# Eighty adaLN tiles on ScalarE's queue instead of SyncE's, in a two-layer decoder trunk on eight cores

### What is the reference?

```python
c_act = jax.nn.silu(c)
for l in range(DEPTH):
    mod = (c_act @ ada_w[l] + ada_b[l])[:, None, :]
    sh1, sc1, g1, sh2, sc2, g2 = jnp.split(mod, 6, axis=-1)
    h = rms_norm(x, norm1_w[l]) * (1 + sc1) + sh1
    proj = h @ w_in[l]
    q, k, v, z, gates = jnp.split(proj, [Q_END, K_END, V_END, Z_END], axis=-1)
    ...                                     # rope, windowed attention, spatial gating
    merged = gate_a * (y_sgu @ proj_a[l]) + gate_b * (y_attn @ proj_b[l])
    x = x + g1 * (merged @ w_out[l])
    h2 = rms_norm(x, norm2_w[l]) * (1 + sc2) + sh2
    x = x + g2 * conv_ffn(h2, ffn_w_gate[l], ffn_w_up[l], ffn_conv_w[l], ffn_conv_b[l], ffn_w_down[l])
return rms_norm(x, final_norm_w)
```

### What does the change do?

The 80 later tiles leave SyncE's program. ScalarE issues them, on its own queue, at the end of its work with a user of blocks: with block b the tiles whose dots go with block b + 3. VectorE does those dots while it stands with block b + 1. The wait for a free place in the ring of 7 moves from SyncE to ScalarE with them. SyncE issues the first 16 tiles, the weight blocks and the other inputs, in the order they had.

```diff
@@ trunk_kernel
-    tile_load = []
-    for used in tiles:
-        b = max(used - LO_AHEAD - 2, 0)
-        while w_after[b + 1] is None or w_after[b + 1] <= used - LO_AHEAD - 2:
-            b += 1
-        tile_load.append(b)
@@ block.sync, for each block b
-                for t in range(ADA_TILES):
-                    if tile_load[t] == b:
-
-                        if t >= ADA_RING:
-                            sp.wait_ge(ada_sum, t - ADA_RING + 1)
-                        sp.dma_start(ADA[:, t % ADA_RING], ada[t]).then_inc(ada_loaded[t % ADA_RING], 16)
                 if w_after[b] is not None:
                     sp.wait_ge(w_done, w_after[b] + 1)
@@ block.scalar
+            def ada_load(used):
+                for t in range(ADA_TILES):
+                    if tiles[t] == used:
+                        if t >= ADA_RING:
+                            act.wait_ge(ada_sum, t - ADA_RING + 1)
+                        act.dma_start(ADA[:, t % ADA_RING], ada[t]).then_inc(ada_loaded[t % ADA_RING], 16)
+
...
             A(COS[:], COS[:], ACT.Sin).then_inc(sine_ready, 1)
+            for b in range(LO_AHEAD + 1):
+                ada_load(b)
             last, older = None, None
             for u in users + [None]:
...
                     if 0 <= w - 3 < UNITS[u.l]:
                         attn_out(u.l, w - 3)
+                for b in u.blocks if u is not None else []:
+                    ada_load(b + LO_AHEAD + 1)
                 last, older = u, last
```

### What did one profiled run look like?

How to read it: one execution, slowest core, us unless ns; L and a number is a source line. 1 busy time by engine, 2 the same in 40 slices (tenths; PEclk the granted TensorE clock), 3 DMA queues, 4 the chain that set the end, 5 groups by cost and what they waited for, 6 DMA issues and landing times.

```text
span 694.1 us, 14617 instructions; the slowest of 8 cores (689.0 to 694.1 us)
## 1 busy us (share of the span) xinstructions
PE 578.7 (83%) x6220; PEld 548.0 (79%) x6220; DVE 416.7 (60%) x891; ACT 235.9 (34%) x484; POOL 77.0 (11%) x65
## 2 busy tenths in 40 slices
PE   0229999289999999939999999987979777598796
PEld 0129999278889999939999999987977667588695
DVE  0998766978665646587888888877235401232112
ACT  1256123023332200237666764366142310122211
POOL 3940305502100000000000000001051000000000
PEclk9759999689999999969999999998999989889999
DMA  7998999997468999944666679999699999979991
GB/s 242 318 338 298 339 319 340 334 327 257 178 245 284 313 311 342 342 164 169 213 227 242 221 225 302 339 329 277 233 287 328 340 360 322 339 247 326 341 342 72
DMA packets 36097, 197.39 MB, mean 284 GB/s; under 512 B 5056, under 2 KB 5440, under 8 KB 19520
## 3 DMA queue, kind: packets, MB, share of 16 engines
q1 hardware_dynamic: 36032, 196.45, 84.2%
HBM read 196.18 MB, written 0.26 MB: 283 GB/s over the span
## 4 chain that ended last, share of the span: by engine, by line
PE 68%; DMA 16%; issue 6%; DVE 5%; SPq 4%; ACT 1%; ACTq 0%; DVEq 0%
PE PS L648 28%; PE PS L628 15%; DMA ADA<-ada 14%; PE PS L629 7%; PE PS L666 6%; PE PS L574 3%; SPq L504 2%; DMA WS<-weights 2%; DVE ADA L971 2%; PE PS L601 1%; PE PS L745 1%; PE PS L585 1%; PE PS L732 1%; PE PS L734 1%; PE PS L733 1%
## 5 line engine op out<-in xcount | busy, mean ns | idle before, releaser
L648 PE MATMUL PS<-HF,WS 128*64 128x66 f32 (+1 forms) x2240 | 155.5, 257 | 18.4 <-issue 14.8
L648 PEld LDWEIGHTS PS<-HF,WS 128*64 128x64 f32 (+1 forms) x2240 | 146.6, 158 | 30.2 <-issue 28.3
L971 DVE CUSTOM_DVE_ANT_0 ADA<-ADA,COND 128x1024 f32<-128x1024 f32 x80 | 107.0, 1363 | 25.8 <-DMA ADA<-ada 25.6
L790 ACT ACTIVATE WH<-WS 128x2048 fp32r<-128x2048 f32 (+1 forms) x44 | 82.2, 1873 | 87.4 <-DMA WS<-weights 86.7
L628 PE MATMUL PS<-H,WH 128*128 128x392 f32 x352 | 105.1, 370 | 4.2 <-DVE H L1033 4.2
L961 DVE TENSOR_TENSOR WL<-WS,WH 128x2048 fp32r<-128x2048 f32 (+1 forms) x44 | 98.1, 2234 | 0.1
L629 PE MATMUL PS<-H,WL 128*128 128x196 f32 x352 | 90.1, 256 | 0.0
L628 PEld LDWEIGHTS PS<-H,WH 128*128 128x128 f32 x352 | 67.7, 192 | 4.6 <-issue 4.6
L629 PEld LDWEIGHTS PS<-H,WL 128*128 128x128 f32 x352 | 68.9, 196 | 0.0
L1301 POOL TENSOR_TENSOR MWM<-MIXW,CST 128x256 f32<-128x256 f32 (+4 forms) x24 | 17.7, 763 | 380.2 <-DMA MIXW<-mixw 319.4
L888 ACT ACTIVATE SM<-SM,NMX 128x257 f32<-128x257 f32 (+2 forms) x48 | 22.5, 469 | 109.4 <-DVE NMX L1226 109.4
(11 more groups left out here) (139 smaller groups left out, 890.3 us busy)
## 6 DMA issues: line engine op xcount, KB each, us to landing
WS<-weights SPq DMA_DIRECT2D x126, 1024.0 KB, 10.2
ADA<-ada SPq DMA_DIRECT2D x96, 512.0 KB, 13.9
WS<-weights SPq DMA_DIRECT2D x8, 768.0 KB, 14.8
LN<-ln SPq DMA_DIRECT2D x2, 1024.0 KB, 14.2
X<-x SPq DMA_DIRECT2D x1, 1296.0 KB, 12.4
MIXW<-mixw SPq DMA_DIRECT2D x2, 512.0 KB, 18.7
MIXB<-mixb SPq DMA_DIRECT2D x1, 784.0 KB, 23.1
CST<-consts SPq DMA_DIRECT2D x1, 768.0 KB, 24.6
```

The source lines that it names most:

```text
L648: ins = mm(PS[p0:p0 + width, 2 * u.slot + j, 0:n], WS[w_slot[b]][:, k, c:c + width], src[:, done + k, c0:c0 + n], start=done + k == 0, sto ...
L790: A(WH[:, piece(b), 0:kt], WS[w_slot[b]][:, 0:kt], ACT.Copy).then_inc(w_hi, 1)
L971: v.tensor_tensor_reduce(tile, tile, COND[:], 1.0, 0.0, ALU.mult, ALU.add, accum_out=ADA_SUM[:, n:n + 1]).then_inc(ada_sum, 1)
```

### How long did it take before?

| | |
|---|---|
| time, median of 3 | 717.66 us (702.41 to 722.83) |
| profiled execution, its time | 695.92 us |
| its span on the slowest core | 694.1 us (689.0 to 694.1 over the cores) |
| TensorE busy | 578.7 us, 83% |
| VectorE busy | 416.7 us, 60% |
| ScalarE busy | 235.9 us, 34% |
| HBM read | 196.18 MB, 283 GB/s over the span |
| chain that ended last | TensorE 68%, DMA 16% (ADA<-ada 14%), issue 6%, VectorE 5% |

### What was predicted before the run?

It took the full DMA (95 to 140 us) as the bound where the adaLN tiles are used, up to about 300 us. Terms +4 + 2 - 4 gave +2 us; it predicted 716 us, range 699 to 733.

### Faster or slower?

The edit cost 7.6% of the run time.

The kernel with the change takes 757.45 us (median of 5, 750.96 to 763.61) against 704.88 us before: 1.076 of the time before, 95% interval 1.069 to 1.084. In every run of the change four to eight of the cores, in pairs, show a mean clock of about 0.88 where the others show 0.92, and the slowest core is one of the former. The cores near 0.92 need 724 to 737 us.

A forecast was written before the change was run, and what follows sets the result against it.

The forecast's parts named there:

- its own sum: Whole kernel: the prediction's terms, +4 + 2 - 4, come to +2 us.
- The wait for Q: Up to about 140 us: weights running ahead delay VectorE's tiles, so TensorE's 15.2 us wait grows by some 4 us.
- the half: Share of the 6 to 12 us of weight transfer put before tiles that was expected to show in TensorE's wait.
- the full DMA: From 95 to 140 us, share 1.00, 334 to 339 GB/s: SyncE's 45.6 us behind dots cost no bandwidth.
- After 300 us no tiles are left: Rest of the kernel after 300 us: the weight stream is as before, so no term was added.
- Four us back before the second norm: At 285.25 us: a weight block that took 13.72 us lands earlier on a queue without tiles, 4 us gained.
- Two us for ScalarE's late start and its issues: ScalarE starts the first tiles later and has 80 issues among its evictions: perhaps 2 us lost.
- scatter: Measured times ranging from 702.41 to 722.83 us, which the prediction called more than its sum of +2 us.

### Why was the prediction wrong?

It said 716 us, hardly a change (717.66 us was the time it started from, and its own sum, 2 us more, would have given 719.7 us); 757.45 us was measured, against 704.88 us before. The main cause is that the adaLN tiles reach VectorE later, and VectorE, which works in order and reduces each tile by one dot, stands between them and what TensorE needs next. On the DMA that was full from 70 to 140 us, the tiles' queue moved 10.68 MB from 60 to 130 us while the other queue, mostly weight blocks, moved 12.39 MB; a tile took 22.9 us to land instead of 16.5 us, and TensorE's wait for the rotated Q, which VectorE writes, grew from 15.2 to 35.0 us (core 3, the slowest before). With the weight queue held back by waits for dots, and nothing else altered, the tiles' queue moved 13.39 MB and the wait fell to 11.8 us. Two further parts are tiles issued too late in layer 0's last product, some 14 us, and a lower clock, some 17 us on the slowest cores.

Where the time went, as the length of four steps in us, each the median of the eight cores, read from the starts of the first score matmul (the one that waits for Q) and of the last matmul of the second, third and final norm's sum of squares in each core's timeline:

| kernel | to the first score | to the second norm | to the third norm | to the final norm |
|---|---|---|---|---|
| before | 140.6 | 163.5 | 299.6 | 82.3 |
| the change, all cores | 159.7 | 168.7 | 329.1 | 82.3 |
| the change, the two cores at full clock | 155.8 | 165.9 | 314.4 | 84.1 |
| weight queue held by the old waits | 149.6 | 170.9 | 317.1 | 82.8 |
| weight queue held by three dots more than that | 145.2 | 173.8 | 316.7 | 83.6 |
| tiles one block earlier | 160.3 | 168.7 | 305.6 | 82.6 |
| last 8 tiles three blocks earlier | 162.7 | 171.6 | 301.0 | 84.3 |
| old waits and both earlier issues | 149.7 | 168.6 | 302.3 | 84.1 |

**The wait for Q: right mechanism, wrong size.** The prediction named it: weight blocks freed of the waits run up to their ring ahead, 6 to 12 us of transfer go before tiles that VectorE needs, and "about half" would show, 4 us. The first step grew by 19 us. There was no row behind the half, and it did not come out: on core 3, counting the dots of the 80 tiles that ScalarE now issues, VectorE was 7.3 us behind the kernel before at the fifth and 20.5 us at the eighteenth, so 13 us were lost in between, the whole of the 6 to 12 us and a little more. With two queues at work at once each got about half of the full DMA for as long as the weights had room (12.39 and 10.68 MB), where one queue in program order had been given 24 tiles of 512 KB and 9 blocks of 1 MB in that stretch, 57% tiles by bytes. The page "DMA: Bandwidth & Descriptors" of the Trainium skill, section "Queues, rings and completion order", states that each DMA engine takes the queues it has work for in turn, a packet at a time. The near even split in bytes and in the engines' time (50.9% and 47.5%) fits turns; in the packets that the profile counts, 1827 and 2928, it is not even, so what makes one turn is not shown here. And the bandwidth spent on weights bought nothing: from 140 to 160 us TensorE stood still with the weight ring full, and the DMA was busy 0.36 of the time. The prediction had read the full DMA rightly, as a sign that the old waits cost no bandwidth, but not the other side of it: those waits were what gave the tiles their share.

**"After 300 us no tiles are left": false.** The last 8 tiles go with layer 0's last product: their dots start at 414.1 to 445.4 us on core 0 before, and at 439.5 to 486.8 us after. There a user has three blocks, and ScalarE issues the tiles of all three at the end of its work with it, while VectorE does two of the three dots within the same user. "One block ahead" is no block ahead there. On the two cores at full clock the step to the third norm grew from 299.6 to 314.4 us; with those 8 tiles issued three blocks earlier, and nothing else altered, it took 301.0 us, and VectorE had 0.5 us of waits for tiles left there on core 0, instead of 21.2 us.

**Four us back before the second norm: did not come.** The prediction expected that the weight block which ended the wait there, 13.72 us on its way, would land earlier on a queue without tiles. The step into the second norm grew, from 163.5 to 168.7 us. Blocks did land sooner, but tiles took the block's place as what the norm waits for. VectorE's waits for tiles from 165 to 310 us grew from 2.1 to 27.9 us on core 3, with the DMA at 0.99 from 260 to 285 us. The chain before that norm, read on cores 0, 3 and 6, hung on a weight block 12.0 to 13.7 us on its way in the kernel before, and in the change and in each of the schedules tried it runs through tiles 7 to 27 us on their way. With the old waits and both earlier issues together it reads, on core 3:

```profile
281.50 10.76 DMA WS<-weights
292.29 1.34 ACT WH L787
293.67 19.42 DMA ADA<-ada
```

ScalarE stood waiting for the weight block, made its high half, and only then issued the tile that VectorE needed next. So ScalarE as the issuer has a part in it; how much isn't isolated by a run. In every variant the step stayed 5 to 10 us longer than before, most where the weights were held back most.

**Two us for ScalarE's late start and its issues: too little.** ScalarE issues the first of its 80 tiles at 54.39 us, on core 3, where SyncE did it at 27.07 us, and the fifth dot of these tiles starts at 82.79 us instead of 75.46 us, 7.3 us late. With the tiles issued one block earlier it starts at 77.06 us, but the eighteenth is as late as in the change, 20.1 us: the shares of the two queues eat the gain. With the weight queue held by three dots more the fifth starts at 83.10 us and the eighteenth 6.9 us late, and Q 4.6 us. So the late start is what is left of the late Q when the shares are put right; this is read from traces, and no run has the earlier issue and that hold together. On cores 0 and 3, TensorE lost time before the first score to late results of ScalarE in one kernel only, 10.0 and 8.2 us, where tiles were issued one block earlier and ScalarE stood in waits for dots. With the old waits and both earlier issues together 717.19 us remained, 1.017 of the time before; the first score is 9 us late there, and the run with the weights held further, where it is 4.6 us late, shows that about half of this is queue shares.

**The clock was not in the prediction.** Cores 2 to 7 were granted 0.81 from about 315 to 470 us; from the second norm to the third they needed a median of 331.7 us, against 314.4 us on cores 0 and 1. That is 17 us on the slowest cores, and it showed again when the change was run a second time (757.63 us). It was missing in most runs of every variant, and pairs of cores show a lower mean clock in 12 of 21 runs of the kernel before too (0.86 to 0.91), which the prediction had in front of it only as scatter, 702.41 to 722.83 us. The four steps sum to 720.2 us on the two full-clock cores of the change, to 717 to 720 us with any one repair, and to 704.7 us with three together; so most of the 20 us by which a single repair shortened the time is this clock. What a repair did is to be read from its own step, and a few us of the others vary between runs: the first two sum to 328.4 us in the change and to 334.3 us with the last 8 tiles earlier, though both programs are the same up to there. Its cause stays open: in the profile of the change those cores had been granted less than full clock before 315 us only around TensorE's waits, and a kernel with the same program up to there mostly kept its clock.

For the whole, at full clock: core 0 lost 20.4 us before the first score, 3.8 us to the second norm, 14.2 us to the third and 1.1 us to the last, core 1 12.3, 1.9, 14.1 and 4.5 us (spans 689.0 and 691.2 us before, 728.5 and 724.1 us after). The lower clock of the other cores makes up the rest. The profiled execution of the kernel before, 695.92 us, was one of its quickest, so differences to it are a few us larger than those of the times.

### What carries over to other kernels?

When a DMA is full, the order and the queues of the issues decide who gets it. A wait that seems to hold one stream up for nothing may be what reserves bandwidth for another; before a stream is set free, ask whose transfers it will take turns with, and whether its consumer can use the lead. An engine that issues between its own work issues only when that work lets it, so its first issue and its waits are part of the price. And "one step ahead" is to be checked at every kind of step: where a user has three blocks, the same line of code issued a tile in the step that needed it.

### What did the runs show of the hardware?

Two queues with work on a full DMA got nearly equal shares, whatever was urgent: 50.9% and 47.5% of the engines' time, 12.39 and 10.68 MB. A weight block's time to landing fell from 18.6 to 10.4 us, while a tile's rose from 16.5 to 22.9 us.

A VectorE dot took 3.27 us instead of 1.23 us while GpSimd worked on the spatial gating, in the kernel before as in the change.

A granted clock of 0.81, neither of TensorE's two levels of 2.4 and 1.2 GHz (1.00 and 0.50 in these rows), held from about 315 to 470 us, but for one wait of TensorE, on pairs of cores: cores 0 and 1 kept 1.00 while cores 2 and 3 of the same die had 0.81. The Trainium skill's page "TensorE: Matmul & The Clock Gate", section "Seeing it yourself", knows such a state, at 81.2%, and says that it takes a whole die; the value agrees with the trace, the extent does not, and the measurement decides.
